# Attention scores with full-height operands, and the forgetting bias as one fp32r matmul

### Which function is being tuned?

```python
D_MODEL, SEQ, DEPTH, HEAD_DIM, N_HEADS = 1024, 256, 2, 64, 16
H_DIL, H_FOX, H_SB = 6, 5, 5           # dilated, forgetting, stick-breaking heads

def reference(x, ...):                  # x: (1, 256, 1024) float32
    h = x
    for layer in range(DEPTH):
        u = _rmsnorm(h, mix_norm[layer])
        h = h + _token_mixer(u, w_in[layer], forget_bias[layer], head_norm[layer], w_out[layer])
        u = _rmsnorm(h, ffn_norm[layer])
        h = h + (_swiglu(u, ...) if layer % 2 == 0 else _moe(u, ...))   # 8 experts, top 2
    return _rmsnorm(h, final_norm)

def _token_mixer(u, w_in, forget_bias, head_norm, w_out):
    proj = jnp.einsum('bsd,de->bse', u, w_in)
    ...                                 # q, k, v: (B, S, 16, 64)
    f_logit = proj[..., 3 * D:] + forget_bias
    log_f_cum = lax.cumsum(jax.nn.log_sigmoid(f_logit), axis=1)
    ...

def _fox_attention(q, k, v, log_f_cum): # per block of 128 queries
        s = jnp.einsum('bqhd,bkhd->bhqk', qblk, k) * scale
        s = s + cblk[..., None] - c_keys[:, :, None, :]
        s = jnp.where(kpos[None, :] <= qpos[:, None], s, NEG)
        p = jax.nn.softmax(s, axis=-1)
        return jnp.einsum('bhqk,bkhd->bqhd', p, v)
```

### Which lines change?

`q_t` and `k_t` are replaced by `flow_t`, which holds the moving operand of a score with both heads of a tile, and by `still_even` and `still_odd`, which hold the stationary one with the other parity's 64 rows at zero. `still_odd` lies in the ninth slot of the weight ring, which the mixer does not use. The copies out of PSUM are split by rows and by heads accordingly; GpSimd zeroes the unused halves once a layer. The negated running sum becomes a pair of an fp32r high part (rows 0 to 4) and an fp32r low part (rows 32 to 36) in a 128-row tile that is zero elsewhere, and `pick` has ones at both rows.

```diff
+        still_even = sb("still_even", [P, KC, S], F32, mixer)
+        flow_t = sb("flow_t", [P, KC, S], F32, mixer)
-        forget_neg = sb("forget_neg", [H_FOX, S], F32, mixer)
-        pick = sb("pick", [H_FOX, H_FOX, P], F32, mixer)
+        forget_pair = sb("forget_pair", [P, S], F32R, mixer)
+        pick = sb("pick", [P, H_FOX, P], F32R, mixer)
...
+        still_odd = raw[:, LAST, :].rearrange("p (k s) -> p k s", k=KC)
+        def still_of(h):
+            return (still_even, still_odd)[h % 2]
...  GpSimd, once a layer ahead of attention
-                pool.memset(pick[:, :, :], 1.0).then_inc(pick_chain, 1)
-                pool.affine_select(out=pick[:, :, :], in_=pick[:, :, :], compare_op=eq, fill=0.0, base=0, ...)
+                pool.memset(forget_pair[:, :].bitcast(F32), 0.0).then_inc(pair_zeroed, 1)
+                pool.memset(pick[:, :, :].bitcast(F32), 0.0).then_inc(pick_chain, 1)
+                pool.affine_select(out=pick..., compare_op=ALU.not_equal, fill=1.0, base=0, ...)
+                pool.affine_select(out=pick..., compare_op=ALU.not_equal, fill=1.0, base=-LOW_ROW, ...)
+                pool.memset(still_even[HEAD_DIM:P, :, :], 0.0).then_inc(pick_done, 1)
+                pool.memset(still_odd[0:HEAD_DIM, :, :], 0.0).then_inc(pick_done, 1)
...  ScalarE, qk_copy
-                dst, g = (q_t, k_t)[j % 2], GROUPS[j // 2]
-                act.activation(dst[:, 2 * g:2 * g + 2, :].rearrange("p k s -> p (k s)"), bank(qk_bank(j)), ACT.Copy,
-                               scale=1.0 if j % 2 else SCALE).then_inc(qk_copied, 1)
+                def stays(h):
+                    return (kind(h) == "stick") == keys
+                def part(rs, c0, c1, stay, h):
+                    dst = still_of(h) if stay else flow_t
+                    return act.activation(dst[rs, 2 * g + c0:2 * g + c1, :], src[rs, c0:c1, :], ACT.Copy, scale=scale)
+                if not any(stays(4 * g + i) for i in range(4)):
+                    ins = part(slice(0, P), 0, 2, False, 0)
+                else:
+                    for odd in range(2):
+                        rs = slice(HEAD_DIM * odd, HEAD_DIM * (odd + 1))
+                        first, second = stays(4 * g + odd), stays(4 * g + 2 + odd)
+                        if first == second:
+                            ins = part(rs, 0, 2, first, odd)
+                        else:
+                            part(rs, 0, 1, first, odd)
+                            ins = part(rs, 1, 2, second, odd)
+                ins.then_inc(qk_copied, 1)
...  VectorE
-                dve.tensor_scalar(forget_neg[:, :], forget_sum[:, :], -1.0, None, ALU.mult
+                dve.tensor_scalar(forget_pair[0:H_FOX, :], forget_sum[:, :], -1.0, None, ALU.mult
+                dve.scalar_tensor_tensor(forget_pair[LOW_ROW:LOW_ROW + H_FOX, :], forget_sum[:, :], -1.0,
+                                         forget_pair[0:H_FOX, :].bitcast(F32), ALU.mult, ALU.subtract
...  TensorE, score
-                    rows_of = slice(HEAD_DIM * (h % 2), HEAD_DIM * (h % 2) + HEAD_DIM)
-                    q, k = q_t[rows_of, h // 2, :], k_t[rows_of, h // 2, :]
+                    q, k = still_of(h)[:, h // 2, :], flow_t[:, h // 2, :]
                     if kind(h) == "stick":
+                        q, k = k, q
...
-                                ins = pe.matmul(dst, pick[:, h - H_DIL, :], forget_neg[:, 0:keys],
+                                ins = pe.matmul(dst, pick[:, h - H_DIL, :], forget_pair[:, 0:keys],
```

More of the change, by code:

```diff
@@ L115, in hybrid_trunk @@
         mixer = ExitStack()
-        q_t = sb("q_t", [P, KC, S], F32, mixer)
-        k_t = sb("k_t", [P, KC, S], F32, mixer)
+        still_even = sb("still_even", [P, KC, S], F32, mixer)
+        flow_t = sb("flow_t", [P, KC, S], F32, mixer)
         v_rows = sb("v_rows", [P, TB, D], F32, mixer)
@@ L202, in hybrid_trunk @@
         pick_chain = sem("pick_chain")
+        pair_zeroed = sem("pair_zeroed")
         pick_done = sem("pick_done")
@@ L283, in hybrid_trunk @@
         HALF_BANKS = ((6, 7), (2, 3))
+        LOW_ROW = 32
         def qk_bank(j):
             return (2, 3)[j % 2] if j < 2 else 6 + j % 2
+        still_odd = raw[:, LAST, :].rearrange("p (k s) -> p k s", k=KC)
+        def still_of(h):
+            return (still_even, still_odd)[h % 2]
         def wrow(w, k0, kn, c0, cn):
@@ L499, in _ @@
                 load_gain(3 * layer + 1)
-                pool.memset(pick[:, :, :], 1.0).then_inc(pick_chain, 1)
-                pool.wait_ge(pick_chain, layer + 1)
-                pool.affine_select(out=pick[:, :, :], in_=pick[:, :, :], compare_op=eq, fill=0.0, base=0,
-                                   pattern=[[-1, H_FOX], [0, P]], channel_multiplier=1).then_inc(pick_done, 1)
+                pool.memset(forget_pair[:, :].bitcast(F32), 0.0).then_inc(pair_zeroed, 1)
+                pool.memset(pick[:, :, :].bitcast(F32), 0.0).then_inc(pick_chain, 1)
+                pool.wait_ge(pick_chain, 2 * layer + 1)
+                pool.affine_select(out=pick[:, :, :], in_=pick[:, :, :], compare_op=ALU.not_equal, fill=1.0, base=0,
+                                   pattern=[[-1, H_FOX], [0, P]], channel_multiplier=1).then_inc(pick_chain, 1)
+                pool.wait_ge(pick_chain, 2 * layer + 2)
+                pool.affine_select(out=pick[:, :, :], in_=pick[:, :, :], compare_op=ALU.not_equal, fill=1.0,
+                                   base=-LOW_ROW, pattern=[[-1, H_FOX], [0, P]], channel_multiplier=1
+                                   ).then_inc(pick_done, 1)
+                pool.wait_ge(pick_done, 3 * layer + 1)
+                pool.memset(still_even[HEAD_DIM:P, :, :], 0.0).then_inc(pick_done, 1)
+                pool.wait_ge(pick_done, 3 * layer + 2)
+                pool.memset(still_odd[0:HEAD_DIM, :, :], 0.0).then_inc(pick_done, 1)
+                pool.wait_ge(pick_done, 3 * layer + 3)
                 if layer == 0:
@@ L577, in qk_copy @@
                 act.wait_ge(used, MIX_BASE[layer] + V_UNITS + j + 1)
-                dst, g = (q_t, k_t)[j % 2], GROUPS[j // 2]
-                act.activation(dst[:, 2 * g:2 * g + 2, :].rearrange("p k s -> p (k s)"), bank(qk_bank(j)), ACT.Copy,
-                               scale=1.0 if j % 2 else SCALE).then_inc(qk_copied, 1)
+                g, keys = GROUPS[j // 2], j % 2 == 1
+                src = bank(qk_bank(j)).rearrange("p (k s) -> p k s", k=2)
+                scale = 1.0 if keys else SCALE
+                def stays(h):
[15 more added lines that the diff above has]
+                ins.then_inc(qk_copied, 1)
             def attention(layer):
@@ L621, in o_square @@
                     g = GROUPS[g]
-                    act.activation(q_t[:, 2 * g:2 * g + 2, :], rows[:, :, g * 256:(g + 1) * 256], ACT.Square
+                    act.activation(flow_t[:, 2 * g:2 * g + 2, :], rows[:, :, g * 256:(g + 1) * 256], ACT.Square
                                    ).then_inc(o_squares, 1)
@@ L983, in o_mean @@
                     for t in range(TB):
-                        sq = q_t[:, :, :].rearrange("p (g t) (h d) -> p g t h d", t=TB, d=HEAD_DIM)
+                        sq = flow_t[:, :, :].rearrange("p (g t) (h d) -> p g t h d", t=TB, d=HEAD_DIM)
                         chain(dve.tensor_reduce(head_mean[:, t, hs].rearrange("p (g h) -> p g h", g=2),
@@ L1084, in mix @@
                 dve.wait_ge(c_summed, layer + 1)
-                dve.tensor_scalar(forget_neg[:, :], forget_sum[:, :], -1.0, None, ALU.mult
+                dve.wait_ge(pair_zeroed, layer + 1)
+                dve.tensor_scalar(forget_pair[0:H_FOX, :], forget_sum[:, :], -1.0, None, ALU.mult
                                   ).then_inc(c_neg_done, 1)
+                dve.wait_ge(c_neg_done, 2 * layer + 1)
+                dve.scalar_tensor_tensor(forget_pair[LOW_ROW:LOW_ROW + H_FOX, :], forget_sum[:, :], -1.0,
+                                         forget_pair[0:H_FOX, :].bitcast(F32), ALU.mult, ALU.subtract
+                                         ).then_inc(c_neg_done, 1)
                 mix_low(layer, 2 + SPLITS)
@@ L1482, in mix @@
                 pe.wait_ge(c_col_done, layer + 1)
-                pe.wait_ge(c_neg_done, layer + 1)
+                pe.wait_ge(c_neg_done, 2 * layer + 2)
                 pe.wait_ge(v_copied, 4 * layer + 4)
-                pe.wait_ge(pick_done, layer + 1)
+                pe.wait_ge(pick_done, 3 * layer + 3)
                 pe.wait_ge(const_done, 6)
```

### Where does the old version spend its time?

One profiled execution on the slowest core, in us unless ns is written; L12 is line 12 of the kernel. 1 busy time (PEld: TensorE's weight loads), 2 busy tenths in 40 slices (PEclk: granted clock), 3 DMA queues, 4 the chain that ended last, 5 costly groups with the idle time before them and its releaser, 6 DMA issues.

```text
span 1346.8 us, 18649 instructions
## 1 busy us (share of the span) xinstructions
PE 1296.4 (96%) x6348; PEld 1071.2 (80%) x6348; DVE 994.2 (74%) x950; ACT 810.9 (60%) x801; POOL 45.8 (3%) x90
## 2 busy tenths in 40 slices
PE   8999899999899998999999999999999999999996
PEld 7988778888688877887887887887887887887885
DVE  5645754444454476988988988988988988988886
ACT  4354443333445444777777777777777777777774
POOL 3101100000100100000000000000000000000000
PEclk9997999999899989999999999999999999999998
DMA  9722255557453232998998999999998999997990
GB/s 323 253 84 94 79 173 187 187 187 250 141 170 112 95 139 80 341 367 308 356 366 310 352 366 309 353 366 311 351 366 307 356 366 309 352 366 256 346 367 38
DMA packets 265867, 351.37 MB, mean 261 GB/s; under 512 B 11748, under 2 KB 230884, under 8 KB 265828
## 3 DMA queue, kind: packets, MB, share of 16 engines
q1 hardware_dynamic: 264820, 347.19, 75.7%
q0 software_dynamic: 1008, 3.67, 0.8%
HBM read 349.77 MB, written 1.05 MB: 260 GB/s over the span
## 4 chain that ended last, share of the span: by engine, by line
PE 94%; DVE 3%; ACT 2%; issue 1%; DMA 0%; POOL 0%; DVEq 0%; POOLq 0%; ACTq 0%
PE psum L1313 28%; PE psum L1314 27%; PE psum L1315 27%; PE psum L1552 2%; PE psum L1340 2%; PE psum L1443 1%; PE psum L1343 1%; PE psum L1296 1%; PE psum L1628 1%; PE psum L1627 1%; PE psum L1637 1%; PE psum L1658 1%; PE psum L1657 0%; DMA gain<-in_mix_norm 0%; DVE rows L859 0%
## 5 line engine op out<-in xcount | busy, mean ns | idle before, releaser
L848 DVE TENSOR_TENSOR w_low<-raw,w_high 128x2048 fp32r<-128x2048 f32 x329 | 752.9, 2293 | 171.3 <-ACT w_high L543 170.9
L543 ACT ACTIVATE w_high<-raw 128x2048 fp32r<-128x2048 f32 x329 | 628.7, 1914 | 116.5 <-PE psum L1315 116.5
L1313 PE MATMUL psum<-w_high,act_high 128*128 128x512 f32 x1008 | 403.3, 400 | 4.2 <-DVE act_low L866 3.1
L1315 PE MATMUL psum<-w_high,act_low 128*128 128x512 f32 x1008 | 395.0, 392 | 0.0
L1314 PE MATMUL psum<-w_low,act_high 128*128 128x512 f32 x1008 | 393.4, 390 | 0.0
L1313 PEld LDWEIGHTS psum<-w_high,act_high 128*128 128x128 f32 x1008 | 189.8, 188 | 41.6 <-DVE act_low L866 3.8
L1315 PEld LDWEIGHTS psum<-w_high,act_low 128*128 128x128 f32 x1008 | 189.6, 188 | 41.2
L1314 PEld LDWEIGHTS psum<-w_low,act_high 128*128 128x128 f32 x1008 | 190.1, 189 | 36.8
L1313 PE MATMUL psum<-w_high,hid_high 128*128 128x512 f32 x440 | 175.3, 398 | 9.7 <-DVE hid_low L1130 9.7
L1314 PE MATMUL psum<-w_low,hid_high 128*128 128x512 f32 x440 | 175.4, 399 | 0.0
L1315 PE MATMUL psum<-w_high,hid_low 128*128 128x512 f32 x440 | 172.8, 393 | 0.0
(11 more groups left out here) (197 smaller groups left out, 924.7 us busy)
## 6 DMA issues: line engine op xcount, KB each, us to landing
raw<-in_moe_w_gate SPq DMA_DIRECT2D x176, 512.0 KB, 4.4
raw<-in_moe_w_up SPq DMA_DIRECT2D x176, 512.0 KB, 5.5
raw<-in_moe_w_down SPq DMA_DIRECT2D x88, 1024.0 KB, 5.6
raw<-in_w_in SPq DMA_DIRECT2D x24, 1024.0 KB, 8.9
raw<-in_dense_w_gate SPq DMA_DIRECT2D x22, 512.0 KB, 3.7
raw<-in_dense_w_up SPq DMA_DIRECT2D x22, 512.0 KB, 4.7
raw<-in_dense_w_down SPq DMA_DIRECT2D x11, 1024.0 KB, 4.7
raw<-in_w_out SPq DMA_DIRECT2D x8, 1024.0 KB, 5.5
```

Of the source, the lines that this page charges most:

```text
L543: act.activation(w_high[:, split, :], raw[:, slot, :], ACT.Copy).then_inc(high_done, 1)
L848: dve.tensor_tensor(w_low[:, split, :], raw[:, slot, :], w_high[:, split, :].bitcast(F32), ALU.subtract).then_inc(low_done, 1)
L1313: pe.matmul(dst, lhs_high, rhs_high, start=first, stop=False)
L1315: return pe.matmul(dst, lhs_low, rhs_high, start=False, stop=last)
```

### How fast was the old version?

| what | value |
|---|---|
| median of 3 runs | 1349.67 us |
| span of the profiled execution | 1346.8 us |
| TensorE matmul busy | 1296.4 us (96%) |
| TensorE weight load busy | 1071.2 us (80%) |
| VectorE busy | 994.2 us (74%) |
| ScalarE busy | 810.9 us (60%) |
| GpSimd busy | 45.8 us (3%) |
| chain that ended last | TensorE 94%, VectorE 3%, ScalarE 2%, issue 1% |
| score matmuls, layer 0 and layer 1 | from 57.8 us; to 473.9 us |

### What was expected?

TensorE, 96% busy, was taken to set the end. Forgetting, stick-breaking and dilated heads save 6.4 + 1.45 + 0.6 = 8.4 us a layer, 17 us in two, giving 1333 us, 8 in 10 between 1328.5 and 1338.5.

### Faster or slower?

Run time went down by 1.3%.

The changed kernel takes 1331.99 us in the median of 4 runs (1331.06 to 1332.32) beside 1349.39 us for the kernel before in the same comparison: a ratio of 0.9872 (95% interval 0.986 to 0.9885), 17.4 us less. The profiled executions last 1346.8 us before and 1330.4 us after, 16.4 us less.

A forecast was written before the change was run, and what follows sets the result against it.

The forecast's parts named there:

- TensorE's length ahead of the tail: Two attention stretches up to the twelfth head: TensorE never waits, so time its scores lose comes off the end, 17 us.
- The price of a forgetting head: From last value matmul to next work: 2.40 us falls to 1.12 with full-height scores and one-pass bias, 1.28 less.
- Stick-breaking and dilated heads: Before the tail, a dilated head falls from 1.17 us to 0.88, 0.29 less; a stick-breaking head the same.
- The copies of queries and keys and the fills: Two or three copy instructions instead of one, more GpSimd fills ahead of attention; both should hide, at up to 1 us cost.
- In the tails the granted clock: Tail of four dilated heads: fuller matmuls holding the clock up add 1 to 2 us; losing it sooner costs as much.
- The way to the other side: Lighter forgetting heads drop the clock among both layers' projections, costing 10 us a layer, ending near 1352 us; slower overall 0.03.

### Why was the prediction right?

The main cause of the 17.4 us is that TensorE no longer changes the span of rows between its matmuls. A 64-row matmul is not slow by itself; each change from one span to another costs 0.14 to 0.20 us at full clock. Before, a forgetting head went from 128 rows to 64, 5, 64, 5 and back to 128, five changes, and took 2.62 us from the last value matmul before it to the second matmul after it. Without changes its four float32 matmuls would take 1.66 us by the starts of full-height ones, so that the five cost 0.96 us, 0.19 each. With the old 5-row bias put back under full-height scores, four changes remained and the head took 2.48 us. With the bias as a full-height fp32r pair under the 64-row scores of before, four changes remained too, at 0.17 us each (1.96 us against 1.28). With the bias widened only to the 64 rows of the head's own scores, still short and still float32, two remained and it took 2.04 us; that kernel took 1342.25 us beside 1348.00. With everything at full height and the bias in float32 it took 1.71 us, and with fp32r, as in the change, 1.28 us.

The rows of TensorE's weight loads show where this time lies. In the group that keeps to one span of 64 rows the load of the next stationary operand starts 0.11 to 0.22 us ahead of its matmul, under the matmul before. At each change of span of a forgetting head of the kernel before it starts at the same time as its matmul (457.85, 458.27, 458.89 and 459.52 us). So the price of a change goes with a load that is not made ahead; whether it is the whole of it no run here shows.

The Trainium skill, page TensorEngine Tiling (Array Packing), section Key Properties, says that changing the tiling mode, and not only the tile, drains TensorE. The runs here agree in that the cost goes with the number of changes of row span, 0.14 to 0.20 us each; that such a change is one of tiling mode they don't show by themselves. The page TensorE: Matmul & The Clock Gate of the Trainium skill, section Why this matters for your kernels, says that a single 32-row matmul takes as long as a 128-row one. These runs agree for 64 rows as long as the neighbours have the same span (0.43 us with 256 columns); next to another span a score took 0.62 to 0.63 us whether it was 64 or 128 rows high.

Point by point:

- That TensorE's length ahead of the tail (a layer's last four heads) comes straight off the end was right. The stretches from the first score to the tail fell by 8.32 and 9.04 us, 17.36 together, where 17 was forecast.
- The price of a forgetting head was right to 0.04 us: 1.16 us after against 1.12 forecast and 2.40 before, by starts up to the first matmul of the next work. Up to the second, which holds the way back to full height, the head gives 1.34 us (2.62 to 1.28) and not the 1.28 forecast. Stick-breaking and dilated heads were forecast at 0.29 us less each and give 0.33 to 0.39 by the same measure (1.28 to 0.89 us for the first stick-breaking heads, 1.39 to 1.05 for the dilated ones). So a layer without waits gives 9.04 us, as layer 1 does, where 8.4 was forecast.
- The prediction priced matmuls one by one and named no mechanism. It took full-height prices from neighbours in the trace and was right in the sum because the change makes every matmul of the stretch full height at once. For half of the change, adding up matmul by matmul would have failed. The fp32r bias alone saved 6.4 us of measured time and the full-height scores alone 3.3 us, and both together 17.4. Ahead of the tails, at a granted clock of 1.00, it is 6.5, 5.5 and 17.36 us.
- The single pass is the smaller part. With the bias at full height in float32 the two stretches were 4.25 us longer than with fp32r; the other 13.1 us of their gain are height.
- The copies of queries and keys and the fills were to cost up to 1 us. TensorE waited 0.40 us for a copy in layer 0's first forgetting head, which took 1.90 us instead of 1.28, and that is most of the 0.72 us by which layer 0 gave less than layer 1. The same wait of 0.40 us stands in all three kernels with the split copies and in none with the single one, so this term was rightly sized. The fills show no wait.
- In the tails the granted clock was named as worth 1 to 2 us either way. Layer 0's tail fell from 19.95 to 18.64 us, but not because fuller matmuls hold the clock up: with 64-row scores kept in the tail and only the bias changed it took 18.63 us, or 18.54 with the bias widened to 64 rows. What changed is when the clock falls. In the kernel before, it was at 0.50 of full speed from 122 to 134 us, with TensorE shown busy throughout. In all the other kernels run here the tail is bound by VectorE and takes 18.5 to 18.9 us.
- What the prediction had no term for is the 2.4 us given back after layer 1's attention. 1.6 us of it lie in the first 10 us of the output projection, whose matmuls start 0.43 us apart at the low clock instead of 0.23, and 0.8 us further on, ahead of the experts, where the low clock lies on more of the work too. 17.36 us ahead of the tails, 1.3 in layer 0's tail and less than 0.4 elsewhere, minus 2.4, make the 16.4 us of the profiled executions; the medians differ by 17.4. That the total came out within about 1 us of the forecast is in part luck: the heads gave more than forecast, and the clock took some of it back.
- The way to the other side that it named, a clock that drops among the projections, did not occur: the granted clock is 1.00 in every 20 us window from 60 to 120 us and from 380 to 440 us.

What stays open is why the low-clock periods fall where they do. They moved in every kernel here and are worth up to 3 us: the kernel with the full-height bias in float32 took 1338.63 us where 1335.8 was expected, and its trace shows the missing 3 us in matmuls at the low clock around the dense stage, far from the change.

### What carries over to other kernels?

Count the changes of row span between neighbouring TensorE matmuls before pricing any of them: a stream of full-height work with small-contraction matmuls strewn in pays 0.14 to 0.20 us at each change, and a matmul on zero-padded operands takes no longer there. Padding only the scores between 5-row bias matmuls took 0.14 us off a head of 2.62; pad all of a group, or at least bring them to one span. When a stage gets shorter by a few us, allow a few us either way for where the lower clock falls, and prefer that it fall where another engine is the limit.

### What did the runs show of the hardware that was not expected?

- A full-height float32 matmul with 256 columns between two 5-row ones takes 0.63 us, and 0.44 us among full-height ones: the neighbour sets the price.
- Four 64-row float32 matmuls of one span in a row cost no more than full-height ones once in (0.23 and 0.43 us); the excursion costs 0.38 us in all.
- The weight load of a matmul starts 0.11 to 0.22 us ahead of it inside such a group, and no sooner than the matmul at a change of span (458.89 us for both, the load unit idle for 0.33 us before it).
- TensorE can be shown busy for every microsecond and still run at 1.2 GHz: 2.00 us busy in each 2 us window from 122 to 134 us in the kernel before, at a granted clock of 0.50.
